# Rewriting the head of the feed-forward input stage: a new order of the split, seed and product steps, and three elementwise operations given to GpSimd

## The chip, the cores and the metric

The kernel runs on one core of one Trainium2 chip. The metric is the device time of one execution in microseconds (us); the median of three runs is compared. A profiled execution of the same program gives the trace from which all rows below are read. In it PE is TensorE (matmul), PEld its weight load, DVE is VectorE, ACT is ScalarE, POOL is GpSimd and SP is SyncE.

## The reference

Two blocks follow one another on 512 tokens of width 1024: a first block (a gated delta rule mixer and a pooling mixer with 256 context tokens), and a second block of two layers. Each layer of the second block is, cut to what matters here:

```
h = h + 0.5 * swiglu(rmsnorm(h, g_ff1), w_ff1_in, w_ff1_out)
h = h + hybrid_mixer(rmsnorm(h, g_mix), ...)
h = h + 0.5 * swiglu(rmsnorm(h, g_ff2), w_ff2_in, w_ff2_out)
h = h + sigmoid(rmsnorm(h, g_ple) @ w_ple_gate) * (p @ w_ple_proj)

def swiglu(x, w_in, w_out):
    a, b = split(x @ w_in, 2)        # w_in: 1024 x 5632
    return (silu(a) * b) @ w_out     # w_out: 2816 x 1024
```

So there are four feed-forwards. The change touches the start of the product `x @ w_in` in each of them.

## The kernel before

Every float32 matmul is made of three matmuls on parts rounded to a shorter format: high part by high part, low part by high part, high part by low part. A high part is made by ScalarE with a copy into the short format, a low part by VectorE with a subtraction. The hidden width of 2816 is cut into 22 tiles of 128; for each tile j there is a pair of weight columns, a (which goes through silu) and b.

The first two pairs (j = 0 and 1) are plain: `project(0)` to `project(3)` are four products of 24 matmuls of 512 columns each, into one bank each. The other 20 pairs (`half_pair`) use a scheme with seven half products instead of eight, with 2 x 2 blocks of x and of the weights: each half product is 12 matmuls of 256 columns. Its inputs are sums of blocks of x, made once per feed-forward (`sum_of(1)` to `sum_of(4)`, tiles `sums`, with `sum_hi` and `sum_lo` for their parts), and differences of weight blocks, made for every pair (`differences`, `second`, `fourth`, then `first_lo`, `second_lo`, `fourth_lo`, `plain_block_lo` for the low parts). TensorE runs in each pair: B11, FIRST, SECOND, the plain block, THIRD, the plain block with sum 4, FOURTH. Some results seed other banks: ScalarE copies B11 to two places (`seed_a`), keeps FIRST aside (`keep_fifth`) and copies the grown a-part into the two b-parts (`seed_b`).

The engines have no planner: each engine's program is an instruction list written by hand, and semaphores are the only links. So a step that waits holds up everything behind it on its engine. The parts of VectorE's list that matter, in the head of each feed-forward (`ff_dve`): sums 1 and 2, `plain_lo(0)` (low part of the weights of `project(2)`), sums 3 and 4, `sum_lo(1)`, `sum_lo(2)`, `plain_lo(1)`, then `first_half_pair`: the differences of pair 2, the reciprocal `rstd` (line 1979, norm factor; in the first feed-forward `first_lo` stands ahead of it, in the others behind it), `scale_plain(0)` (a-part scaled, b-part copied out of its bank), `plain_block_lo`, `second_lo`, `gate(0)`, `sum_lo(3)`, `hidden_lo(0)`, `sum_lo(4)`, `scale_plain(1)`, and the steps of pair 3. After it the loop over pairs 3 to 20 begins, then pair 21.

ScalarE makes the high parts, a square root (`act_std`), and silu; the first silu of a head has to load silu's table first. GpSimd squares and adds the rows of h for the norm (`pool_square`) while the stage ahead of the feed-forward ends, and then waits for the output product of the feed-forward.

In the text the four feed-forwards are heads one to four: head one and three come first in a layer (the layer's x is made by eight `plain_x` copies at their start), two and four follow a mixer.

Of the kernel before, what the change touches and what calls it, by code (L numbers as in the profile page):

```python
# [9 lines left out]
F32 = mybir.dt.float32  # L10
F32R = mybir.dt.float32r
ACT = mybir.ActivationFunctionType
ALU = mybir.AluOpType
# [36 lines left out]
FT = D_FF // 128  # L50
# [10 lines left out]
CREDIT = 2  # L61
# [221 lines left out]
def left(name):  # L283

    return HALF_SEMS[name][1]
# [1631 lines left out]
def transformer_layers(K):  # L1917


    nc, S = K.nc, K.S  # L1920
# [100 lines left out]
    def ff_pe(pe, l, w):  # L2021
        q = norm_index(l, 2 * w)
        f = 2 * l + w
        s0, v0 = K.slab(l, ("ff1in", "ff2in")[w]), K.evic(l, ("ff1in", "ff2in")[w])

        def project(n, bank, xs):
            pe.wait_ge(S.raw_read, s0 + n + 1 + CREDIT)
            if n < 2:
                pe.wait_ge(S.evac, v0 + n + 1)
            else:  # L2030
                pe.wait_ge(S.evac, v0 + CREDIT)
            for k in range(8):
                if xs:
                    pe.wait_ge(S.xg_ready, 8 * q + k + 1)
                last = mm3(pb[bank][:, :], n % 2, k, xgh[:, k, :], xgl[:, k, :], k == 0, k == 7)
            last.then_inc(S.slab_done, 1)
        project(0, 0, True)
        if q > 0:
            pe_sum_squares(pe, q)
        project(1, 1, False)  # L2040
        project(2, 3, False)
        if q == 0:
            pe_sum_squares(pe, q)
            K.final_pe(pe)

        for bank in (2, 5):
            nc.tensor.matmul(pb[bank][:, :], K.identr[:, :], xgh[:, 0, :], start=True, stop=True)
        project(3, 4, False)

        def product(out, hi, lo, x, start=False):  # L2050
            for k in range(4):
# [6 lines left out]
        def half_pair(j, p, first=False, end=False):  # L2058
            n = HALF_PAIRS * f + j - PLAIN_PAIRS

            def sums(i):
                if first:
                    pe.wait_ge(S.suml_ready, left("suml_ready") + 4 * f + i)
                return K.sh[i - 1], K.sl[i - 1]

            def block(i):
                return K.bh[:, i, :], K.bl5[:, i, :]
            pe.wait_ge(S.raw_read, s0 + 2 * j + 1 + CREDIT)
            product(pb[6][:, 0:256], *block(B11), half_x("11"), True).then_inc(S.product_done, 1)
            if first:  # L2070
                pe.wait_ge(S.rstd_ready, q + 1 + CREDIT)
            product(pb[7][:, 0:256], *block(FIRST), sums(1), True).then_inc(S.product_done, 1)

            def second():
                pe.wait_ge(S.diff_ready, left("diff_ready") + 2 * n + 1)
                pe.wait_ge(S.seeded, left("seeded") + 4 * n + 1)
                product(half_out(p, "a_right"), *block(SECOND), sums(2)).then_inc(S.product_done, 1)

            def plain():
                pe.wait_ge(S.raw_read, s0 + 2 * j + 2 + CREDIT)  # L2080
                pe.wait_ge(S.seeded, left("seeded") + 4 * n + 1)
                product(half_out(p, "a_left"), K.bxh[:, 0, :], K.bxl[:, 0, :], half_x("12")).then_inc(S.product_done, 1)
            if first:
                plain()
                second()
            else:
                second()
                plain()
            pe.wait_ge(S.seeded, left("seeded") + 4 * n + 3)
            product(half_out(p, "a_right"), *block(THIRD), sums(3)).then_inc(S.product_done, 1)  # L2090
            if not end:
                product(half_out(p, "b_left"), K.bxh[:, 1, :], K.bxl[:, 1, :], sums(4)).then_inc(S.slab_done, 1)
            pe.wait_ge(S.seeded, left("seeded") + 4 * n + 4)
            pe.wait_ge(S.diff_ready, left("diff_ready") + 2 * n + 2)
            product(half_out(p, "a_right"), *block(FOURTH), half_x("22")).then_inc(S.slab_done, 1)
            if end:
                product(half_out(p, "b_left"), K.bxh[:, 1, :], K.bxl[:, 1, :], sums(4)).then_inc(S.slab_done, 1)
# [26 lines left out]
    def ff_act(act, l, w):  # L2124
# [25 lines left out]
        def silu(j, plain=False):  # L2150
            act.wait_ge(S.evac, v0 + 2 * j + (3 if plain else 4))
            act.wait_ge(S.g_ready, FT * f + j + CREDIT)
            nc.scalar.activation(K.t1[:, :], K.t1[:, :], ACT.Silu).then_inc(S.silu_ready, 1)

        def hidden_hi(j):
            act.wait_ge(S.g_ready, FT * f + j + 1 + CREDIT)
            nc.scalar.activation(hid_h[:, j, :], K.t2[:, :], ACT.Copy).then_inc(S.hidh_ready, 1)
# [15 lines left out]
        def plain_block_hi(j, p):  # L2173
            act.wait_ge(S.slab_done, s0 + 2 * j - 1 + CREDIT)
            nc.scalar.activation(K.bxh[:, :, :], raw_pair[p][:, :].rearrange("p (s c) -> p s c", c=1024)[:, :, 512:1024], ACT.Copy)\
                .then_inc(S.wh_ready, 1)
# [47 lines left out]
        def first_half_pair(j, p):  # L2224

            first_hi(j, p, True)
            plain_block_hi(j, p)
            second_hi(j, True)
            seed_a(j, p)
            silu(0, True)  # L2230
            keep_fifth(j, True)
            sum_hi(4)
            hidden_hi(0)
            fourth_hi(j)
            seed_b(j, p, "b_left", 4)
            silu(1, True)
            seed_b(j, p, "b_right", 5)
            hidden_hi(1)
            first_hi(j + 1, 1 - p)
            second_hi(j + 1)  # L2240
            plain_block_hi(j + 1, 1 - p)
# [7 lines left out]
        if q == 0:  # L2249
            act_std(act, q)  # L2250
            K.final_act(act)
        sum_hi(3)
        first_half_pair(PLAIN_PAIRS, 0)
        with act.Fori(0, HALF_PAIRS // 2 - 1) as i:
            for p in (1, 0):
# [21 lines left out]
    def ff_dve(dve, l, w):  # L2277
# [13 lines left out]
        def sum_of(i):  # L2291

            if i == 1:
                dve.wait_ge(S.plain_ready, left("plain_ready") + 8 * f + 8)
                a, b, op = K.xg[:, 0:4, 256:512], K.xg[:, 4:8, 256:512], ALU.add
            elif i == 3:
                a, b, op = K.xg[:, 0:4, 0:256], K.xg[:, 0:4, 256:512], ALU.subtract
            elif i == 2:
                dve.wait_ge(S.sum_made, left("sum_made") + 4 * f + 1)
                a, b, op = K.sf[:, 0, :, :], K.xg[:, 0:4, 0:256], ALU.subtract  # L2300
            else:
                dve.wait_ge(S.sum_made, left("sum_made") + 4 * f + 2)
                a, b, op = K.xg[:, 4:8, 0:256], K.sf[:, 1, :, :], ALU.subtract
            nc.vector.tensor_tensor(K.sf[:, i - 1, :, :], a, b, op).then_inc(S.sum_made, 1)

        def sum_lo(i):
            dve.wait_ge(S.sumh_ready, left("sumh_ready") + 4 * f + i)
            nc.vector.tensor_tensor(K.sl[i - 1][:, :, :], K.sf[:, i - 1, :, :], K.sh[i - 1][:, :, :].bitcast(F32), ALU.subtract)\
                .then_inc(S.suml_ready, 1)

        def scale_plain(j):
            dve.wait_ge(S.slab_done, s0 + 2 * j + 1 + CREDIT)
            nc.vector.tensor_tensor(K.t1[:, :], pb[3 * j][:, :], rstd[:, :], ALU.mult).then_inc(S.evac, 1)
            dve.wait_ge(S.slab_done, s0 + 2 * j + 2 + CREDIT)
            dve.wait_ge(S.hid_ready, FT * f + j + CREDIT)
            nc.vector.tensor_copy(K.t2[:, :], pb[3 * j + 1][:, :]).then_inc(S.evac, 1)

        def sum_b(j, p, end=False):
            dve.wait_ge(S.slab_done, s0 + 2 * j + (2 if end else 1) + CREDIT)
# [74 lines left out]
        def first_half_pair(j, p):  # L2394

            differences(j, p)
            second(j, p)
            fourth(j, p)
            if q == 0:
                first_lo(j, p)  # L2400
            dve_rstd(dve, q, v0)
            if q > 0:
                first_lo(j, p)
            scale_plain(0)
            plain_block_lo(j, p)
            second_lo(j)
            gate(0)
            sum_lo(3)
            hidden_lo(0)
            sum_lo(4)  # L2410
            scale_plain(1)
            differences(j + 1, 1 - p)
            fourth_lo(j)
            gate(1)
            second(j + 1, 1 - p)
            fourth(j + 1, 1 - p)
            hidden_lo(1)
            first_lo(j + 1, 1 - p)
            second_lo(j + 1)
            sum_b(j, p)  # L2420
            scale_a(j, p)
# [1 line left out]
        sum_of(1)  # L2423
        sum_of(2)
        plain_lo(0)
        sum_of(3)
        sum_of(4)
        sum_lo(1)
        sum_lo(2)
        plain_lo(1)  # L2430
# [51 lines left out]
    def ff_pool(pool, l, w):  # L2482
        q = norm_index(l, 2 * w)
        f = 2 * l + w
        v0, v1 = K.evic(l, ("ff1in", "ff2in")[w]), K.evic(l, ("ff1out", "ff2out")[w])
        pool.wait_ge(S.slab_done, K.slab(l, ("ff1out", "ff2out")[w]) + CREDIT)
        if w == 0:
            forget_pool(pool, l)
        pool_square(pool, q + 1, 0, v1, first=True)
        with pool.Fori(1, 8) as m:  # L2490
            pool_square(pool, q + 1, m, v1 + m)
# [811 lines left out]
```

## Time and profile before

| | |
|---|---|
| runs | 2997.68, 3007.65, 3007.08 us; median 3007.08 us |
| profiled execution | 3003.65 us, of which the span from first to last instruction is 3001.3 us |
| TensorE busy | 2901.6 us (97% of the span) |
| VectorE busy | 2128.3 us (71%) |
| ScalarE busy | 1394.4 us (46%) |
| GpSimd busy | 455.7 us (15%) |
| mean granted TensorE clock | 0.989 of full speed |

The busy times are of single engines and overlap. The 2.35 us between span and the execution's time lie outside all instructions.

### The profile page before, as it was taken

To read this page: it belongs to the slowest core of one execution; us is meant where nothing else is said; L and a number is where in the kernel's file an instruction comes from. 1 tells how busy PE (TensorE), PEld (TensorE's weight loads), DVE (VectorE), ACT (ScalarE), POOL (GpSimd) and SP (SyncE) were. 2 spreads that over 40 slices of the span, in tenths; PEclk is the share of its full clock that TensorE was granted. 3 is DMA by queue.
4 is the path that set the end of the run, shared out by engine and by line. 5 is a ranking of instruction groups with operands and counts; after the bars stand their busy time and mean duration, and the time that the engine had idled before them with its cause. 6 is when DMAs were issued, how large, how long until landed. Compare 5 with 4: busy or idle time off the path is not lost.

```text
span 3001.3 us, 50795 instructions
## 1 busy us (share of the span) xinstructions
PE 2901.6 (97%) x18548; PEld 2497.8 (83%) x18548; DVE 2128.3 (71%) x3193; ACT 1394.4 (46%) x2305; POOL 455.7 (15%) x356
## 2 busy tenths in 40 slices
PE   7999999889999999999999999999999999999998
PEld 3888888777799988777799988799888777899886
DVE  5677676455699745987799745899547886899545
ACT  3645555454366522334456522566323334566322
POOL 0113112184600010000300012100110000200012
PEclk9999999999999999999999999999999999999998
DMA  6212022123222322232323323233223222323322
GB/s 258 64 42 63 24 55 61 34 84 116 98 98 98 105 96 81 93 96 77 99 98 106 107 97 109 72 105 111 88 88 97 94 78 85 105 98 112 106 95 73
DMA packets 97244, 275.09 MB, mean 92 GB/s; under 512 B 35712, under 2 KB 36864, under 8 KB 95760
## 3 DMA queue, kind: packets, MB, share of 16 engines
q1 hardware_dynamic: 94016, 267.89, 27.3%
q10 hardware_dynamic: 2768, 4.25, 0.5%
q8 instruction: 92, 1.51, 0.2%
q0 software_dynamic: 320, 1.05, 0.1%
q14 instruction: 48, 0.39, 0.0%
HBM read 267.88 MB, written 5.28 MB: 91 GB/s over the span
## 4 chain that ended last, share of the span: by engine, by line
PE 84%; DVE 6%; ACT 3%; issue 2%; DMA 0%; ACTq 0%; DVEq 0%; POOL 0%; SPq 0%; POOLq 0%
PE bank L149 16%; PE bank L151 16%; PE bank L150 16%; PE bank L2053 8%; PE bank L2054 8%; PE bank L2055 8%; PE bank L1616 1%; DVE weights_lo L142 1%; ACT weights_hi L137 1%; PE bank L1679 1%; PE bank L1630 1%; PE bank L2544 1%; PE bank L2565 1%; PE bank L2555 1%; DVE short_conv L1152 1%
## 5 line engine op out<-in xcount | busy, mean ns | idle before, releaser
L142 DVE TENSOR_TENSOR weights_lo<-weights_raw,weights_hi 128x1024 fp32r<-128x1024 f32 (+2 forms) x258 | 396.9, 1538 | 326.5 <-ACT weights_hi L137 323.2
L137 ACT ACTIVATE weights_hi<-weights_raw 128x1024 fp32r<-128x1024 f32 (+2 forms) x250 | 285.3, 1141 | 432.1 <-PE bank L151 425.1
L149 PE MATMUL bank<-x_hi,weights_hi 128*128 128x512 f32 x832 | 336.8, 405 | 4.7 <-DVE x_lo L1943 3.0
L151 PE MATMUL bank<-x_hi,weights_lo 128*128 128x512 f32 x832 | 326.4, 392 | 0.0
L150 PE MATMUL bank<-x_lo,weights_hi 128*128 128x512 f32 x832 | 325.3, 391 | 0.0
L2053 PE MATMUL bank<-sum_hi,block_hi 128*128 128x256 f32 x960 | 270.9, 282 | 4.6 <-ACT bank L2205 3.7
L150 PE MATMUL bank<-hidden_lo,weights_hi 128*128 128x512 f32 x704 | 273.9, 389 | 0.0
L149 PE MATMUL bank<-hidden_hi,weights_hi 128*128 128x512 f32 x704 | 273.9, 389 | 0.0
L151 PE MATMUL bank<-hidden_hi,weights_lo 128*128 128x512 f32 x704 | 273.9, 389 | 0.0
L2054 PE MATMUL bank<-sum_lo,block_hi 128*128 128x256 f32 x960 | 270.5, 282 | 0.0
L2055 PE MATMUL bank<-sum_hi,block_lo 128*128 128x256 f32 x960 | 269.2, 280 | 0.0
L149 PE MATMUL bank<-normed_hi,weights_hi 128*128 128x512 f32 (+1 forms) x512 | 196.2, 383 | 10.6 <-ACT grid L1004 7.0
L2053 PE MATMUL bank<-x_hi,block_hi 128*128 128x256 f32 x640 | 181.9, 284 | 13.7 <-DVE block_lo L2357 7.7
L149 PEld LDWEIGHTS bank<-x_hi,weights_hi 128*128 128x128 f32 x832 | 157.2, 189 | 39.3 <-issue 4.9
L150 PE MATMUL bank<-normed_lo,weights_hi 128*128 128x512 f32 (+1 forms) x512 | 188.1, 367 | 0.0
L151 PE MATMUL bank<-normed_hi,weights_lo 128*128 128x512 f32 (+1 forms) x512 | 188.0, 367 | 0.0
L2053 PEld LDWEIGHTS bank<-sum_hi,block_hi 128*128 128x128 f32 x960 | 181.3, 189 | 5.8 <-ACT bank L2205 4.4
L151 PEld LDWEIGHTS bank<-x_hi,weights_lo 128*128 128x128 f32 x832 | 156.8, 188 | 34.2
L150 PEld LDWEIGHTS bank<-x_lo,weights_hi 128*128 128x128 f32 x832 | 157.2, 189 | 31.1 <-issue 1.7
L2055 PEld LDWEIGHTS bank<-sum_hi,block_lo 128*128 128x128 f32 x960 | 181.5, 189 | 0.0
L2054 PEld LDWEIGHTS bank<-sum_lo,block_hi 128*128 128x128 f32 x960 | 181.2, 189 | 0.0
L2055 PE MATMUL bank<-x_hi,block_lo 128*128 128x256 f32 x640 | 180.9, 283 | 0.0
(436 smaller groups left out, 7323.8 us busy)
## 6 DMA issues: line engine op xcount, KB each, us to landing
raw_pair<-w_ff1in SPq DMA_DIRECT2D x42, 1024.0 KB, 4.9
raw_pair<-w_ff2in SPq DMA_DIRECT2D x42, 1024.0 KB, 4.9
weights_raw<-w_mix SPq DMA_DIRECT2D x72, 512.0 KB, 3.5
weights_raw<-w_ff1out SPq DMA_DIRECT2D x32, 704.0 KB, 4.1
weights_raw<-w_ff2out SPq DMA_DIRECT2D x32, 704.0 KB, 4.1
weights_raw<-w_tail SPq DMA_DIRECT2D x42, 512.0 KB, 3.6
mod_weights<-w_mod SPq DMA_DIRECT2D x6, 2048.0 KB, 16.7
weights_raw<-w_dn SPq DMA_DIRECT2D x24, 512.0 KB, 3.7
```

Source lines behind the costliest of these rows:

```text
L137: nc.scalar.activation(K.wh[:, slot, 0:cols], K.raw[:, slot, 0:cols], ACT.Copy).then_inc(S.wh_ready, 1)
L142: nc.vector.tensor_tensor(K.wl[:, slot, 0:cols], K.raw[:, slot, 0:cols], K.wh[:, slot, 0:cols].bitcast(F32), ALU.subtract).then_inc(S.raw_ ...
L149: nc.tensor.matmul(out, K.wh[:, slot, a:b], xh, start=start, stop=False)
L150: nc.tensor.matmul(out, K.wh[:, slot, a:b], xl, start=False, stop=False)
L151: return nc.tensor.matmul(out, K.wl[:, slot, a:b], xh, start=False, stop=stop)
L1152: ins = nc.vector.scalar_tensor_tensor(out=acc[:, base + lo:base + hi], in0=K.hv[i][:, base + lo + k - 2:base + hi + k - 2], scalar=K.wk[: ...
L1616: last = nc.tensor.transpose(pb[turn_bank(i)][:, 128 * q:128 * q + 128], K.e[:, q, t, :], K.ident[:, :])
L1630: last = nc.tensor.matmul(pb[3 + i % 2][own, 64 * q:64 * q + 64], K.bl[t][own, q, :] if i < STEPS_FIRST else K.bt[t][own, q, own], K.dd[ow ...
L1679: last = nc.tensor.matmul(pb[scan_bank(n, d)][:, part(j)], K.e[:, c, t, :], K.rr[:, c, :] if n else K.vs[:, t, j, :], start=True, stop=True)
L2053: nc.tensor.matmul(out, hi[:, a], x[0][:, k, :], start=start and k == 0, stop=False, skip_group_check=True)
L2054: nc.tensor.matmul(out, hi[:, a], x[1][:, k, :], start=False, stop=False, skip_group_check=True)
L2055: last = nc.tensor.matmul(out, lo[:, a], x[0][:, k, :], start=False, stop=(k == 3), skip_group_check=True)
```

## The change

- TensorE: `project(1)` and `project(3)` write banks 4 and 5 in place of 1 and 4, the two matmuls with the identity go to banks 1 and 2, and in the first half pair SECOND comes ahead of the plain block, as in the loop.
- VectorE: the b-part of a plain pair is no longer copied out of its bank; `gate_plain` multiplies it with the silu straight from the bank. The order in the head is new. Sums 3 and 4 and `sum_lo(3)` leave VectorE.
- GpSimd: makes sums 3 and 4 and `sum_lo(3)`, at the start of each feed-forward.
- ScalarE: a silu on one column (`silu_table`) right after `sum_hi(3)`; `silu(0)` ahead of `second_hi`, `silu(1)` and `hidden_hi(0)` ahead of `keep_fifth`, `seed_b` after SECOND and ahead of `fourth_hi`.

```diff
 ff_pe:
-        project(1, 1, False)
+        project(1, 4, False)
         project(2, 3, False)
...
-        for bank in (2, 5):
+        for bank in (1, 2):
             nc.tensor.matmul(pb[bank][:, :], K.identr[:, :], xgh[:, 0, :], start=True, stop=True)
-        project(3, 4, False)
+        project(3, 5, False)
...
-            if first:
-                plain()
-                second()
-            else:
-                second()
-                plain()
+            second()
+            plain()
 ff_act:
+        def silu_table():
+            nc.scalar.activation(K.s5[:, 0:1], K.eps[:, 0:1], ACT.Silu)
...
             first_hi(j, p, True)
             plain_block_hi(j, p)
+            silu(0, True)
             second_hi(j, True)
             seed_a(j, p)
-            silu(0, True)
+            silu(1, True)
+            hidden_hi(0)
             keep_fifth(j, True)
             sum_hi(4)
-            hidden_hi(0)
+            seed_b(j, p, "b_left", 3)
             fourth_hi(j)
-            seed_b(j, p, "b_left", 4)
-            silu(1, True)
+            hidden_hi(1)
             seed_b(j, p, "b_right", 5)
-            hidden_hi(1)
...
         sum_hi(3)
+        silu_table()
         first_half_pair(PLAIN_PAIRS, 0)
 ff_dve:
         def sum_lo(i):
             dve.wait_ge(S.sumh_ready, left("sumh_ready") + 4 * f + i)
+            if i == 4:
+                dve.wait_ge(S.suml_ready, left("suml_ready") + 4 * f + 3)
...
         def scale_plain(j):
             dve.wait_ge(S.slab_done, s0 + 2 * j + 1 + CREDIT)
-            nc.vector.tensor_tensor(K.t1[:, :], pb[3 * j][:, :], rstd[:, :], ALU.mult).then_inc(S.evac, 1)
+            dve.wait_ge(S.g_ready, FT * f + j + CREDIT)
+            nc.vector.tensor_tensor(K.t1[:, :], pb[3 * j][:, :], rstd[:, :], ALU.mult).then_inc(S.evac, 2)
+
+        def gate_plain(j):
             dve.wait_ge(S.slab_done, s0 + 2 * j + 2 + CREDIT)
+            dve.wait_ge(S.silu_ready, FT * f + j + 1 + CREDIT)
             dve.wait_ge(S.hid_ready, FT * f + j + CREDIT)
-            nc.vector.tensor_copy(K.t2[:, :], pb[3 * j + 1][:, :]).then_inc(S.evac, 1)
+            nc.vector.tensor_tensor(K.t2[:, :], pb[4 + j][:, :], K.t1[:, :], ALU.mult).then_inc(S.g_ready, 1)
...
             scale_plain(0)
             plain_block_lo(j, p)
+            gate_plain(0)
+            scale_plain(1)
             second_lo(j)
-            gate(0)
-            sum_lo(3)
             hidden_lo(0)
+            gate_plain(1)
             sum_lo(4)
-            scale_plain(1)
             differences(j + 1, 1 - p)
             fourth_lo(j)
-            gate(1)
+            first_lo(j + 1, 1 - p)
             second(j + 1, 1 - p)
             fourth(j + 1, 1 - p)
             hidden_lo(1)
-            first_lo(j + 1, 1 - p)
             second_lo(j + 1)
...
         plain_lo(0)
-        sum_of(3)
-        sum_of(4)
         sum_lo(1)
         sum_lo(2)
         plain_lo(1)
 ff_pool:
+        pool.wait_ge(S.sum_made, left("sum_made") + 4 * f + 2)
+        nc.gpsimd.tensor_tensor(K.sf[:, 2, :, :], K.xg[:, 0:4, 0:256], K.xg[:, 0:4, 256:512], ALU.subtract).then_inc(S.sum_made, 1)
+        nc.gpsimd.tensor_tensor(K.sf[:, 3, :, :], K.xg[:, 4:8, 0:256], K.sf[:, 1, :, :], ALU.subtract).then_inc(S.sum_made, 1)
+        pool.wait_ge(S.sumh_ready, left("sumh_ready") + 4 * f + 3)
+        pool.wait_ge(S.suml_ready, left("suml_ready") + 4 * f + 2)
+        nc.gpsimd.tensor_tensor(K.sl[2][:, :, :], K.sf[:, 2, :, :], K.sh[2][:, :, :].bitcast(F32), ALU.subtract).then_inc(S.suml_ready, 1)
         pool.wait_ge(S.slab_done, K.slab(l, ("ff1out", "ff2out")[w]) + CREDIT)
```

## Rows read from the trace of the kernel before

**Rows 1.** Busy time by stretch: us, PE, PEld, DVE, ACT, POOL, granted clock, DMA.
```profile
1486.00:1530.00 44.00, 40.13 (x223) 35.04 (x222) 40.15 (x44) 23.73 (x31) 2.66 (x2) 0.96 0.23 77
1534.00:1544.00 10.00, 10.00 (x87) 10.00 (x86) 9.00 (x12) 6.44 (x11) 0.00 (x0) 1.00 0.32 107
```

**Rows 2.** TensorE's waits: whole span, then head one; us in total, times, longest.
```profile
PE bank L2053 <- DVE block_lo L2357: 7.7, 4, 1.9
...
PE bank L2053 <- ACT bank L2195: 0.5, 1, 0.5
```

**Rows 3.** TensorE in order of time, head two: start, us.
```profile
1509.83 0.28 PE L2053 MATMUL bank<-x_hi,block_hi 128*128 128x256 f32 x1
...
1511.25 0.28 PE L2053 MATMUL bank<-sum_hi,block_hi 128*128 128x256 f32 x1
...
1516.56 0.39 PE L2053 MATMUL bank<-sum_hi,block_hi 128*128 128x256 f32 x1 [0.91 <-ACT bank L2205]
...
1524.30 0.39 PE L2053 MATMUL bank<-x_hi,block_hi 128*128 128x256 f32 x1 [1.92 <-DVE block_lo L2357]
```

**Rows 4.** VectorE in order of time, head two.
```profile
1494.01 1.22 DVE L2288 TENSOR_TENSOR weights_lo<-raw_pair,weights_hi 128x1024 fp32r<-128x1024 f32 x1
...
1499.81 1.23 DVE L2288 TENSOR_TENSOR weights_lo<-raw_pair,weights_hi 128x1024 fp32r<-128x1024 f32 x1
1500.95 0.68 DVE L2343 TENSOR_TENSOR differences<-raw_pair 128x512 f32<-128x512 f32 x1
...
1503.60 3.35 DVE L1979 RECIPROCAL rstd<-bank 128x512 f32<-128x512 f32 x1
1506.99 1.23 DVE L2357 TENSOR_TENSOR block_lo<-raw_pair,block_hi 128x1024 fp32r<-128x1024 f32 x1
...
1511.19 1.23 DVE L2367 TENSOR_TENSOR block_lo<-differences,block_hi 128x1024 fp32r<-128x1024 f32 x1 [0.65 <-ACT block_hi L2185]
```

**Rows 5.** ScalarE in order of time, head two.
```profile
1512.05 1.28 ACT L2153 ACT_TABLE_LOAD   x1
```

**Rows 6.** GpSimd, then VectorE, in order of time, ahead of head two.
```profile
1482.44 1.04 POOL L1958 TENSOR_TENSOR squares<-h 128x512 f32 x1 [1.54 <-DVE h L2942]
1483.56 1.62 POOL L1960 TENSOR_TENSOR square_sum<-square_sum,squares 128x512 f32<-128x512 f32 x1
...
1483.95 2.31 DVE L142 TENSOR_TENSOR weights_lo<-weights_raw,weights_hi 128x1024 fp32r<-128x1024 f32 x1
```

**Rows 7.** GpSimd, then VectorE, in order of time, before head one.
```profile
789.52 1.30 POOL L1907 TENSOR_TENSOR first_square_sum<-first_square_sum,squares 128x512 f32<-128x512 f32 x1
...
789.62 0.75 DVE L1348 SCALAR_TENSOR_TENSOR h<-bank,modulation,h 128x512 f32<-128x512 f32 x1 [1.07 <-PE bank L151]
```

**Rows 8.** Instruction groups of GpSimd, shapes apart: busy us, mean ns.
```profile
L1835 POOL TENSOR_TENSOR values<-values,key_norm 128x1536 f32<-128x1536 f32 x4 | 14.7, 3672 | 67.7 <-DVE small_inverse L1240 67.7
...
L1838 POOL TENSOR_TENSOR decayed_keys<-decayed_keys,tail_by_square 128x1536 f32<-128x1536 f32 x4 | 11.0, 2761 | 0.0
```

**Rows 9.** VectorE in order of time, head one.
```profile
814.79 2.33 DVE L2304 TENSOR_TENSOR sums<-plain_x,sums 128x1024 f32<-128x1024 f32 x1
...
819.32 1.21 DVE L2288 TENSOR_TENSOR weights_lo<-raw_pair,weights_hi 128x1024 fp32r<-128x1024 f32 x1
...
824.62 3.35 DVE L1979 RECIPROCAL rstd<-bank 128x512 f32<-128x512 f32 x1
```

**Rows 10.** TensorE in order of time, head one.
```profile
842.24 0.39 PE L2053 MATMUL bank<-x_hi,block_hi 128*128 128x256 f32 x1 [1.92 <-DVE block_lo L2357]
```

**Rows 11.** Busy time by stretch, columns as in the first group.
```profile
595.00:600.00 5.00, 2.67 (x6) 2.15 (x7) 2.28 (x5) 4.13 (x9) 3.32 (x4) 0.50 0.51 161
600.00:605.00 5.00, 5.00 (x17) 3.97 (x16) 1.48 (x1) 1.71 (x3) 3.84 (x3) 0.70 0.32 105
...
1525.00:1530.00 5.00, 5.00 (x33) 5.00 (x33) 5.00 (x8) 1.72 (x4) 0.00 (x0) 0.70 0.18 38
...
2615.00:2620.00 5.00, 3.20 (x15) 3.20 (x16) 5.00 (x7) 3.50 (x6) 0.00 (x0) 0.68 0.00 0
```

More of the change, by code:

```diff
@@ L2295, in sum_of @@
                 a, b, op = K.xg[:, 0:4, 256:512], K.xg[:, 4:8, 256:512], ALU.add
-            elif i == 3:
-                a, b, op = K.xg[:, 0:4, 0:256], K.xg[:, 0:4, 256:512], ALU.subtract
-            elif i == 2:
+            else:
                 dve.wait_ge(S.sum_made, left("sum_made") + 4 * f + 1)
                 a, b, op = K.sf[:, 0, :, :], K.xg[:, 0:4, 0:256], ALU.subtract
-            else:
-                dve.wait_ge(S.sum_made, left("sum_made") + 4 * f + 2)
-                a, b, op = K.xg[:, 4:8, 0:256], K.sf[:, 1, :, :], ALU.subtract
             nc.vector.tensor_tensor(K.sf[:, i - 1, :, :], a, b, op).then_inc(S.sum_made, 1)
```

## The prediction

> **What bounds the kernel now.** I read the busy times by stretch first. In the loop of half pairs TensorE is busy all of the time and VectorE 9.00 of 10 us; in head two TensorE has 40.13 of 44 us and VectorE 40.15 [rows 1]. So only the heads have something to give, and there the two engines share the bound. The waits of TensorE name who ends its gaps: the largest group, four times 1.9 us, waits for the low part of pair 3's first weight blocks, once in each head [rows 2]. The order of time on TensorE gives the price of a head. A half product lasts 1511.25 - 1509.83 = 1.42 us, so the seven of a pair would take 9.94; from B11 of pair 2 to B11 of pair 3 it took 1524.30 - 1509.83 = 14.47 [rows 3]. Each head thus loses 4.53 us between those two points. Four heads make 18 us, 0.6% of the span: even a perfect repair is small.
>
> Last I read VectorE ahead of that loss. From `plain_lo(1)` at 1499.81 it goes without a gap through differences, reciprocal and `first_lo`, and `first_lo` (1506.99 plus 1.23) is 1.6 us ahead of TensorE's B11 [rows 3, 4]. That 1.6 us is all the room VectorE has there.
>
> **What the change removes.** VectorE loses, in each head, two sums and one low part of 128x1024 (a 1.14 us step each: 1499.81 to 1500.95 is one [rows 4]) and two copies. The new order is the loop's: SECOND is waited for first, `first_lo(3)` comes earlier. The silu table load of 1.28 us [rows 5] leaves the path to the first gate. It moves behind `sum_hi(3)`. In heads two to four ScalarE then waits for `project(2)` anyway, which covers it; in head one it ends before the work that I find late below, so it costs nothing there either. The bank moves cost nothing: the same matmuls to other, free banks. No DMA is added, and SP waits for nothing new; pair 3's weights are asked for some 2 us later, behind `plain_lo(1)`, and needed only by the differences of pair 3, some 15 us after that, so that is covered too.
>
> **What it adds: three GpSimd operations of 128x1024 per head.** The trace has none of this size. Two thirds of the 128x1536 rows give 1.84 and 2.45 us [rows 8]; twice the 128x512 addition of 1.30 gives 2.60 [rows 7]. I take 2.4, because the dearer 1536 row and the addition have two different input tiles, as these do, and keep 1.84 and 2.60 as bounds.
>
> The Trainium skill prices this from another side. Its GPSIMD Engine Reference, section 3.1, has an addition of 2048 columns at 4497 ns, and section 4.1 advises VectorE for such work; half of it is an estimate of 2.25 us. The rows here lie on both sides of that, and by it the sum below would be 0.45 us smaller per head.
>
> What matters more is what a GpSimd operation does to VectorE. Ahead of head two GpSimd began an addition at 1483.56 and ended it at 1485.18. VectorE began a 128x1024 subtraction at 1483.95, and it took 2.31 us instead of 1.23 [rows 4, 6]: it stood still until 1483.95 + 1.08 = 1485.03, 0.14 before GpSimd's end. And GpSimd's addition took 1.62 instead of 1.30, having stood behind the VectorE operation ahead. So the two take turns, for whole instructions. It isn't so for a VectorE operation with one input in a PSUM bank: one ran beside a GpSimd addition in 0.75 us, and the addition in its 1.30 [rows 7]. The differences, sums and low parts here all have two SBUF inputs.
>
> **Head two, step by step**, on the old trace's clock. A VectorE instruction behind a GpSimd one starts 0.14 us before its end, and the other way round; the time in which GpSimd wakes up lies inside these waits.
> - `plain_lo(0)` runs 1494.01 to 1495.23. GpSimd is released by sum 2 and takes 1495.09 to 1497.49 for sum 3.
> - `sum_lo(1)` is issued at 1495.15 and waits to 1497.35, end 1498.57. GpSimd's sum 4: 1498.43 to 1500.83. `sum_lo(2)` waits to 1500.69, end 1501.91.
> - `plain_lo(1)` follows at 1501.83, end 1503.05. `project(3)` needs it only at about 1504.5: covered, by `project(2)`.
> - `sum_lo(2)` releases GpSimd's `sum_lo(3)`: 1502.91 to 1505.31. The first difference waits to 1505.17, where it was at 1500.95: 4.22 later. That is three waits of 2.2 less the two sums removed.
>
> From there nothing slows VectorE, but it is 4.22 late and had 1.6 of room. The reciprocal moves to 1507.82, `first_lo` to 1511.21, end 1512.43.
> - TensorE's B11 starts at 1512.5, 2.65 late. With 0.1 for the first matmul after a stall, B11 and FIRST end at 1515.44.
> - VectorE: `scale_plain(0)` 1512.35, `plain_block_lo` 1512.95, `gate_plain(0)` 1514.09 (its silu ends at 1513.8, with the table there), `scale_plain(1)` 1514.81, `second_lo` 1515.41 to 1516.64. SECOND at 1516.68, a stall of 1.24.
> - Then five products, 7.2 us, to 1523.9. Their seeds and low parts are each ready 0.7 us or more ahead. `first_lo(3)` hangs on ScalarE's last seed (after THIRD, 1521.2) and ends at 1523.85: B11 of pair 3 at 1523.93, against 1524.30. Gain 0.37.
> - In pair 3 VectorE is behind. After `first_lo(3)` come second, fourth, `hidden_lo`, `second_lo` (end 1526.92, needed 1526.87), two scalings and `plain_block_lo` (end 1529.26, needed 1528.5). Stalls with refills: 1.2. After that the loop's 1 us of room per pair [rows 1] takes up the rest.
>
> So head two, and head four like it, come out 1.2 - 0.37 = 0.83 us slower. Head three has the same rhythm, but its pair 3 stalled before already, as head one's did, by 0.5 plus a refill of 0.1 for a seed [rows 2]: 0.83 - 0.57 = 0.26 slower.
>
> **Head one** starts with GpSimd still in the square sums; VectorE's fourth sum took 2.33 us at 814.79 for that [rows 9]. `sum_lo(1)` and `sum_lo(2)` take the places of sums 3 and 4, to 817.12. Then it goes in turns: GpSimd's sum 3 to 819.38, `plain_lo(1)` at 819.24 as before (819.32), sum 4 to 822.72, one difference, `sum_lo(3)` 823.12 to 825.52, the other differences, `first_lo` at 827.43, the reciprocal at 828.57 instead of 824.62. B11 starts at 828.7, FIRST, which needs the bank that the reciprocal reads, at 831.97, SECOND at 836.29; as in head two B11 of pair 3 follows 7.25 later, at 843.54, against 842.24 [rows 10]. That is 1.30 later, with pair 3's 1.2 less 0.57: 1.93 slower.
>
> **Sum.** 1.93 + 0.83 + 0.26 + 0.83 = 3.85 us slower. TensorE's clock stays out of it: in heads two and four it fell from 2.4 to 1.2 GHz right after the gaps, which costs 5 x 0.30 = 1.5 us in each [rows 11], and with gaps of about the same sum I keep two such falls. The profiled execution took 3003.65 us, its span of 3001.3 and 2.35 around it; so 3007.5. That execution lies 3.4 below the median of 3007.08 and inside the runs (2997.68 to 3007.65), so I give it for the median too. Against 3007, 0.5% is 15 us; about what a measurement of this kernel can tell from no change.
>
> Bounds. With 1.84 per operation each head gets up to 3 x 0.56 = 1.7 us back, 6.7 in all: 2.9 faster. With 2.60 it is 2.4 more: 6.3 slower. Clock falls in no head or in all four: 3 less or 3 more. The forecast's own range is 2997.8 to 3013.
>
> **The rivals.**
> - *GpSimd's work is free.* If the three operations ran beside VectorE, the reciprocal stays at 1503.60, `second_lo` at 1511.19 is in time, all seven products run without a gap to 1519.77: 4.53 gained, 1.2 lost in pair 3, so 3.3 in heads two and four, 3.9 in three. In head one the table load of 1.28 and its small silu then do stand ahead of `first_lo`, and 0.5 is left. Sum 11.0, with both clock falls gone 14: 2989.7 to 2992.7. For it speaks the room on GpSimd; against it the turns in every overlap I read [rows 6, 9]. Chance 0.10.
> - *The clock falls for longer, and the kernel is slower.* The gaps ahead of B11 and SECOND come at the end of a stretch with TensorE full. Where TensorE waited much, the clock stayed low for 7 us and more: 5 x 0.50 + 5 x 0.30 = 4.0 us lost [rows 11]. With 5 us lost in all four heads instead of 1.5 in two, 17 are added to the 3.85: 3024. It decides from about 3.6 us a head. Against it: TensorE is full again after the gaps here, and heads one and three had no fall. Chance 0.05.
> - *The table is not kept:* a copy between `silu_table` and silu loads another one, and 1.28 comes back ahead of the gate. Copies already run between the square root's load and silu's without a load. `gate_plain(0)` would come 1.0 later, SECOND too: 4 us more, 3011.5. Chance 0.03; within 0.5%.
>
> Chances: forecast 0.82, the three rivals 0.10, 0.05 and 0.03. Of the first rival about half, and a little of the scatter of runs, is faster by over 0.5%: 0.07. Slower 0.05. Same 0.88. The range goes from the upper end of the first rival to the forecast's end: 2992 to 3013.
>
> **What would show it.** In the changed trace: GpSimd's sums at 2 to 5 us with the wait in them; `sum_lo(1)`, `sum_lo(2)` and the first difference in each head at over 3 us; the reciprocal about 4 us later against the head's start; a TensorE wait of 2 to 3 us for `block_lo` of line 2357 ahead of the first B11, and one of about 1.2 ahead of SECOND, where the four waits of 1.9 were. The prediction is wrong if VectorE's operations keep 1.22 us beside GpSimd's, if the wait at B11 is missing, or if the clock by stretch is low for more than 5 us in a head.

## The result, and the profile after

The changed kernel takes 3013.66 us (median of 13 runs, 3009.74 to 3016.56); the kernel before took 3004.33 us beside it (13 runs). The ratio is 1.0032, 95% interval 1.0025 to 1.004: 9.3 us slower, where the prediction's sum was 3.85. That is inside the 0.5% which the prediction called no change, but its 3007.5 is 6.2 too low, and the median lies 0.66 above the range. GpSimd's hold on VectorE was read rightly; in pair 3 the prediction followed the wrong engine, and its term for the stall there was too small. The profiled execution has a span of 3012.1 us, 10.8 more than before.

TensorE's waits (us in total, times, longest):

```profile
PE bank L2053 <- ACT bank L2194: 9.6, 4, 2.4
PE bank L2053 <- DVE block_lo L2358: 9.3, 4, 2.5
...
PE bank L2053 <- DVE block_lo L2368: 4.0, 2, 2.8
...
PE bank L2053 <- DVE rstd L1979: 1.5, 1, 1.5
```

The four waits of 1.9 us for pair 3's low part [rows 2] are gone. In their place stand four of 2.3 us on average for `block_lo` of line 2358 ahead of B11 of pair 2, as forecast, and four of 2.4 us on ScalarE's line 2194, `seed_a`, which were not. Head two on TensorE and VectorE, in order of time (start, duration, and in brackets the idle time ahead and what ended it):

```profile
1517.38 0.39 PE L2053 MATMUL bank<-x_hi,block_hi 128*128 128x256 f32 x1 [2.46 <-DVE block_lo L2358]
...
1521.67 0.39 PE L2053 MATMUL bank<-sum_hi,block_hi 128*128 128x256 f32 x1 [1.19 <-DVE block_lo L2368]
...
1528.88 0.38 PE L2053 MATMUL bank<-x_hi,block_hi 128*128 128x256 f32 x1
...
1534.37 0.39 PE L2053 MATMUL bank<-sum_hi,block_hi 128*128 128x256 f32 x1 [2.39 <-ACT bank L2194]
```

```profile
1496.49 1.21 DVE L2299 TENSOR_TENSOR sums<-plain_x 128x1024 f32<-128x1024 f32 x1
...
1501.33 5.47 DVE L2305 TENSOR_TENSOR sum_lo<-sums,sum_hi 128x1024 fp32r<-128x1024 f32 x2 [1.23 <-ACT sum_hi L2144]
...
1507.86 2.88 DVE L2344 TENSOR_TENSOR differences<-raw_pair 128x512 f32<-128x512 f32 x1
...
1512.71 3.35 DVE L1979 RECIPROCAL rstd<-bank 128x512 f32<-128x512 f32 x1
1516.10 1.23 DVE L2358 TENSOR_TENSOR block_lo<-raw_pair,block_hi 128x1024 fp32r<-128x1024 f32 x1
...
1518.97 0.68 DVE L2317 TENSOR_TENSOR t<-bank,t 128x512 f32<-128x512 f32 x1
...
1520.40 1.22 DVE L2368 TENSOR_TENSOR block_lo<-differences,block_hi 128x1024 fp32r<-128x1024 f32 x1
...
1530.68 1.22 DVE L2368 TENSOR_TENSOR block_lo<-differences,block_hi 128x1024 fp32r<-128x1024 f32 x1
...
1532.41 0.68 DVE L2327 TENSOR_TENSOR t<-bank,rstd 128x512 f32<-128x512 f32 x1
1533.01 1.21 DVE L2363 TENSOR_TENSOR plain_block_lo<-raw_pair,plain_block_hi 128x1024 fp32r<-128x1024 f32 x1
```

GpSimd in the same head, then ScalarE, with the table load that stood at 1512.05 [rows 5] and what follows VectorE's 1532.41:

```profile
1499.04 3.33 POOL L2485 TENSOR_TENSOR sums<-plain_x 128x1024 f32<-128x1024 f32 x1 [3.56 <-DVE sums L2299]
1502.32 3.40 POOL L2486 TENSOR_TENSOR sums<-plain_x,sums 128x1024 f32<-128x1024 f32 x1
1506.95 3.24 POOL L2489 TENSOR_TENSOR sum_lo<-sums,sum_hi 128x1024 fp32r<-128x1024 f32 x1 [1.23 <-DVE sum_lo L2305]
```

```profile
1505.66 1.28 ACT L2152 ACT_TABLE_LOAD   x1
...
1533.20 0.63 ACT L2149 ACTIVATE t<-t 128x512 f32<-128x512 f32 x1 [1.20 <-DVE t L2327]
1533.74 0.58 ACT L2194 ACTIVATE bank<-bank 128x512 f32<-128x512 f32 x1
```

The head begins 4.87 us later than in the trace before (`plain_lo(0)` 1498.88 against 1494.01 [rows 4]). With that taken off, the prediction's steps stand beside the trace like this:

| Head two, clock of the trace before | Predicted | Trace |
|---|---|---|
| GpSimd's sum 3, sum 4, low part end | 1497.49, 1500.83, 1505.31 | 1497.50, 1500.85, 1505.32 |
| Reciprocal begins | 1507.82 | 1507.84 |
| `first_lo` begins | 1511.21 | 1511.23 |
| B11 of pair 2, and its stall | 1512.5, 2.65 | 1512.51, 2.46 |
| SECOND of pair 2, and its stall | 1516.68, 1.24 | 1516.80, 1.19 |
| B11 of pair 3 | 1523.93 | 1524.01 |
| `second_lo` of pair 3 ends | 1526.92 | 1527.03 |
| Stall at SECOND of pair 3 | part of 1.2 for the whole pair | 2.39 |

Down to the last line every step is met within 0.12 us (the stall at B11 within 0.2). `second_lo` of pair 3 is there in time, and TensorE waits on for another 2.4 us: for `seed_a(3)`, 1533.74. ScalarE has it behind `silu(2)`, 1533.20, and that waits for `scale_a(2)`, VectorE's 1532.41, the sixth operation behind `first_lo(3)`.

Head one, where GpSimd began in the square sums and the fourth sum had been held before [rows 9], on TensorE:

```profile
830.41 0.36 PE L2053 MATMUL bank<-x_hi,block_hi 128*128 128x256 f32 x1 [2.06 <-DVE block_lo L2358]
...
833.58 0.39 PE L2053 MATMUL bank<-sum_hi,block_hi 128*128 128x256 f32 x1 [1.52 <-DVE rstd L1979]
...
838.05 0.39 PE L2053 MATMUL bank<-sum_hi,block_hi 128*128 128x256 f32 x1 [2.79 <-DVE block_lo L2368]
...
850.77 0.39 PE L2053 MATMUL bank<-sum_hi,block_hi 128*128 128x256 f32 x1 [2.40 <-ACT bank L2194]
```

It begins 1.59 us later than before (first sum of x 809.92 against 808.33). On the old clock B11, FIRST and SECOND stand at 828.82, 831.99 and 836.46; the prediction had 828.7, 831.97 and 836.29. Here too the step that it had not is the last, 2.40 us on line 2194 where the old head waited 0.5 [rows 2].

What each head cost, from VectorE's first sum of x to its last `hidden_lo` of that feed-forward, comes from two starts per head (before, head two: 1491.62 and 1718.41). The heads make 9.69 of the 10.8 us between the two spans. A fall is a stretch behind one of the head's gaps in which the granted clock went from 2.4 to 1.2 GHz for some 3 us:

| | Head one | two | three | four | Sum | Falls |
|---|---|---|---|---|---|---|
| Before, us | 227.22 | 226.79 | 226.13 | 226.85 | | 0, 1, 0, 1 |
| After, less before | +3.36 | +0.84 | +3.10 | +2.39 | +9.69 | 0, 0, 2, 2 |
| Predicted | +1.93 | +0.83 | +0.26 | +0.83 | +3.85 | as before |

The clock by stretch, after, in head two (first two rows) and at the same points of head three (columns as in [rows 1]):

```profile
1515.00:1520.00 5.00, 2.62 (x22) 2.63 (x23) 4.83 (x6) 2.04 (x3) 0.00 (x0) 1.00 0.00 0
...
1530.00:1535.00 5.00, 2.61 (x22) 2.41 (x22) 5.00 (x8) 3.42 (x6) 0.00 (x0) 1.00 0.00 0
```

```profile
1925.00:1930.00 5.00, 2.67 (x14) 2.13 (x13) 4.96 (x4) 0.92 (x2) 0.00 (x0) 0.88 0.00 0
1930.00:1935.00 5.00, 5.00 (x36) 5.00 (x36) 4.45 (x7) 4.04 (x8) 0.00 (x0) 0.78 0.64 211
...
1945.00:1950.00 5.00, 4.45 (x24) 4.45 (x25) 4.80 (x8) 2.55 (x6) 0.00 (x0) 0.66 0.64 209
```

Head two kept 2.4 GHz through all of its gaps; head three fell twice. The two falls came out at 229.23 against 227.63, only 1.6 us: the first one's slow products filled the wait at SECOND that stands behind them anyway (line 2368 is waited for twice above, in heads one and two, not four times).

### The profile page after: what moved, and what is told of

It is laid out like the page before. It is cut to its first block, busy times and chain, and to the rows that moved or that the text cites. A ratio compares the mean times of both kernels' runs of the same rounds, so it can differ in the third digit from the quotient of the medians.

```text
span 3012.1 us, 50799 instructions
## 1 busy us (share of the span) xinstructions
PE 2908.2 (97%) x18548; PEld 2504.2 (83%) x18548; DVE 2136.9 (71%) x3173; ACT 1396.3 (46%) x2309; POOL 493.4 (16%) x368
## 4 chain that ended last, share of the span: by engine, by line
PE 45%; DVE 3%; ACT 1%; issue 1%; ACTq 0%; DVEq 0%
PE bank L149 8%; PE bank L151 8%; PE bank L150 8%; PE bank L2053 7%; PE bank L2054 6%; PE bank L2055 6%; PE bank L2548 0%; PE bank L2569 0%; PE bank L2559 0%; ACT weights_hi L137 0%; DVE weights_lo L142 0%; DVE sum_lo L2305 0%; DVE rstd L1979 0%; DVE x_lo L1943 0%; DVE block_lo L2358 0%
## 5 line engine op out<-in xcount | busy, mean ns | idle before, releaser
L2053 PE MATMUL bank<-x_hi,plain_block_hi 128*128 128x256 f32 x640 | 180.5, 282 | 0.0
```

Of the source, the lines that this page charges most:

```text
L2053: nc.tensor.matmul(out, hi[:, a], x[0][:, k, :], start=start and k == 0, stop=False, skip_group_check=True)
```

## The experiments

Ratios are of each kernel to the kernel before, timed beside it; the last columns come from one profiled execution of each kernel: heads one to four of its profile against those of before, in us, and the falls.

| Kernel | Median, us | Ratio | 95% interval | Heads | Falls |
|---|---|---|---|---|---|
| Changed kernel | 3013.66 | 1.0032 | 1.0025 to 1.004 | +3.36, +0.84, +3.10, +2.39 | 0, 0, 2, 2 |
| e1 order alone | 3002.02 | 0.9995 | 0.9986 to 1.0005 | +3.97, -2.67, -0.85, -1.07 | 2, 0, 0, 1 |
| e2 GpSimd alone | 3016.62 | 1.0045 | 1.003 to 1.006 | +3.97, +3.05, +3.18, +2.71 | 0, 2, 1, 1 |
| e3 after, seed first | 3002.58 | 0.9993 | 0.9984 to 1.0002 | +1.79, -0.60, +0.07, -0.70 | 0, 1, 1, 1 |
| e4 after, low part later | 3006.57 | 1.0009 | 1.0 to 1.0017 | +4.17, +0.13, -0.63, +0.09 | 2, 1, 0, 1 |
| e5 order alone, seed first | 2993.59 | 0.9971 | 0.9961 to 0.9981 | +0.88, -4.20, -3.34, -4.17 | 1, 0, 0, 0 |
| e6 low part later, seed first | 2996.21 | 0.9978 | 0.9968 to 0.9987 | +1.13, -2.91, -2.18, -2.97 | 1, 0, 0, 0 |
| e7 before, seed first | 2998.86 | 0.9989 | 0.998 to 0.9998 | -0.74, -0.02, -0.45, +0.04 | 0, 1, 0, 1 |
| e8 as e5, one low part on GpSimd | 2993.34 | 0.9963 | 0.9949 to 0.9976 | +1.50, -4.86, -4.04, -4.90 | 1, 0, 0, 0 |
| e9 as e5, head one reordered | 2991.02 | 0.9959 | 0.9946 to 0.9971 | +0.14, -4.18, -3.26, -4.18 | 1, 0, 0, 0 |
| e10 after, no `silu_table` | 3013.09 | 1.0033 | 1.0021 to 1.0044 | +4.70, +2.46, +3.10, +0.80 | 1, 2, 2, 0 |
| e11 as e5, head one reordered again | 2986.98 | 0.9945 | 0.9931 to 0.996 | -2.28, -4.21, -3.31, -4.18 | 0, 0, 0, 0 |

**The two halves of the change, each alone.** e1 is the changed kernel with all sums on VectorE:

```diff
         plain_lo(0)
+        sum_of(3)
+        sum_of(4)
         sum_lo(1)
...
+            sum_lo(3)
             sum_lo(4)
             differences(j + 1, 1 - p)
```

with the three GpSimd instructions and their waits gone. 

> The new head, with sums 3 and 4 back on VectorE behind plain_lo(0) and the low part of sum 3 on VectorE ahead of that of sum 4. Theory (each GpSimd operation of 128x1024 holds VectorE for 2.2 us, and pair 3 stalls because its seed_a stands behind silu(2)): the reciprocal is back where it was before the change, B11 of pair 2 has no stall, B11 of pair 3 comes about 4.5 us earlier than before the change, the stall of 2.4 us at SECOND of pair 3 stays. That is 2 to 3 us a head: 2995 us, 2990 to 3000, about 9 faster than before. Rival (the new order is what costs, GpSimd's operations do little): as the changed kernel, 3013 plus or minus 3.

e2 is the kernel before, its head's order kept, with the three operations on GpSimd as in the change:

```diff
         plain_lo(0)
-        sum_of(3)
-        sum_of(4)
         sum_lo(1)
...
             gate(0)
-            sum_lo(3)
             hidden_lo(0)
```

> The kernel before with its old head, and only the two sums and the low part moved to GpSimd. Theory: VectorE's first difference comes 4.2 us late in each head, B11 of pair 2 stalls 2.6 us, and of this 1.14 comes back where the low part of sum 3 is gone; about 3 us a head, 3016 us, 3012 to 3020. Rival (the order costs, GpSimd does not): 3004 plus or minus 3, or a few us faster for the work taken off VectorE.

e2 came as the theory had it: 1.0045, and TensorE waits eight times for a low part of a first block, in pairs 2 and 3 of each head, where it waited four times for 1.9 us [rows 2]:

```profile
PE bank L2053 <- DVE block_lo L2354: 17.0, 8, 2.5
```

e1 was a miss in size: 0.9995 where 0.997 was expected, though not the rival's 1.003. In head two it did what the theory says: the reciprocal lies 11.98 us behind the first sum, as before, and the head, with no fall, is 3.51 us shorter than in the changed kernel (224.12 against 227.63). Head one ate the gain:

```profile
826.12 0.39 PE L2053 MATMUL bank<-sum_hi,block_hi 128*128 128x256 f32 x1 [1.39 <-DVE rstd L1979]
...
830.58 0.38 PE L2053 MATMUL bank<-sum_hi,block_hi 128*128 128x256 f32 x1 [2.78 <-DVE block_lo L2371]
...
844.81 0.39 PE L2053 MATMUL bank<-sum_hi,block_hi 128*128 128x256 f32 x1 [2.40 <-ACT bank L2194]
```

SECOND, which the new order asks for ahead of `plain()`, waits 2.78 us there, because `second_lo` comes behind reciprocal, two scalings, `plain_block_lo` and a gate; and both this gap and that of pair 3 were followed by a fall. So in the new order's head two, with no fall in either kernel, GpSimd's three operations cost 3.5 us; in the whole kernel they cost some 11 us (1.0032 against 0.9995). The new order by itself is worth nothing that was measured.

**The stall in pair 3.** e3 is the changed kernel with one line moved in ScalarE's loop of half pairs:

```diff
             fourth_hi(j)
+            seed_a(j, p)
             silu(j - 1)
-            seed_a(j, p)
             keep_fifth(j)
```

> The changed kernel, with seed_a(j) ahead of silu(j-1) in the loop of half pairs on ScalarE; nothing else. Theory (SECOND of pair 3 waits for seed_a(3), which waits behind silu(2) for scale_a(2) on VectorE): the stall of 2.4 us is gone, VectorE's low parts then end last with about 1.0 us of stalls, so some 1.4 us a head: 3008 us, 3003 to 3010. Rival (as the prediction had it, VectorE's second_lo and plain_block_lo of pair 3 are what is late, and the seed only looks so): less than 1.5 us in all, 3012 to 3014.

```profile
PE bank L2053 <- ACT bank L2194: 2.2, 4, 0.6
```

```profile
1529.40 0.57 ACT L2194 ACTIVATE bank<-bank 128x512 f32<-128x512 f32 x1
1530.70 0.63 ACT L2149 ACTIVATE t<-t 128x512 f32<-128x512 f32 x1 [0.72 <-DVE t L2327]
```

`seed_a` is out 1.3 us ahead of silu, the stall at SECOND fell from 2.4 to 0.55, and VectorE's low parts don't take its place. The kernel is 11 us faster than the changed one, more than the theory had. Head one, with no fall in either kernel, shows the stall's price: 1.57 us. Head two lost 1.44, although it has a fall now that it had not in the changed kernel; heads three and four lost 3.0 and 3.1, since the second fall of the clock went with the gap that stood ahead of it. In heads without a fall the same edit took 1.53 off e1 (head two, 224.12 to 222.59 in e5) and 1.55 off e4 (head three, 225.50 to 223.95 in e6). Head three of e1 lost 2.49, but it began, at 1899.81, in a fall of the stage ahead that ended only at 1900.3; e5's began 1.9 us behind the end of such a fall.

The same edit on the order alone is e5. 

> The new head with all sums on VectorE (as in the run of the order alone) and seed_a(j) ahead of silu(j-1). Theory: the stall of 2.4 us at SECOND of pair 3 is the order's, in every kernel with the new head, and goes with this edit here as it did beside GpSimd's operations (1.5 us a head, and up to 1.5 more where the clock fell behind that gap): 3002 less 6 to 11, so 2992, 2989 to 2997. Rival (the seed's edit only made good what GpSimd had delayed): 3000 to 3003.

It took 2993.6, as expected. On the kernel before, it is e7. 

> The kernel before, with seed_a(j) ahead of silu(j-1); nothing else. Theory: the old head stalls at SECOND of pair 3 by 0.5 us in two of its four heads only, since first_lo(3) is late there and B11 with it; 1 to 2 us faster, 3003, 3000 to 3005. Rival (the seed's place is worth 2 us or more in any head): 2996.

Its profile gained what the theory said (0.74 and 0.45 us, heads one and three); the median of 2998.86 lies below the expected range: it gained 3.3, and the interval reaches from 0.6 to 6, so the size is not settled by the times. The stall is the new order's, then: the old head came to pair 3 late enough to hide it.

**GpSimd's hold on VectorE.** e4 is the changed kernel with one wait more, ahead of GpSimd's third operation:

```diff
         pool.wait_ge(S.suml_ready, left("suml_ready") + 4 * f + 2)
+        pool.wait_ge(S.diff_made, left("diff_made") + 4 * HALF_PAIRS * f + 4)
```

> The changed kernel, where GpSimd begins the low part of sum 3 only when all four differences of pair 2 are made, so beside VectorE's reciprocal, which has one SBUF input and writes a PSUM bank. Theory: the first difference takes 0.7 instead of 2.88 us, the reciprocal keeps its 3.35 us, everything behind it comes 2.2 us earlier, and B11 of pair 2 stalls 0.3 instead of 2.5: 3005 us, 3002 to 3008. Rival (GpSimd holds VectorE whatever it runs, so that the wait only moves to the reciprocal): 3013 plus or minus 2.

```profile
1506.93 0.68 DVE L2344 TENSOR_TENSOR differences<-raw_pair 128x512 f32<-128x512 f32 x1
...
1509.58 3.35 DVE L1979 RECIPROCAL rstd<-bank 128x512 f32<-128x512 f32 x1
```

```profile
1509.83 2.40 POOL L2490 TENSOR_TENSOR sum_lo<-sums,sum_hi 128x1024 fp32r<-128x1024 f32 x1 [5.05 <-DVE difference_last L2354]
```

The first difference takes 0.68 us instead of 2.88, and behind it reciprocal and low part run side by side, each at its own price: 3.35 us as before, and 2.40. Head three, with no fall, is 2.13 us shorter than the changed kernel's head two. So the wait moves nowhere; the VectorE operations that stood still beside GpSimd's in these rows all have two SBUF inputs. The reciprocal has none: it reads a PSUM bank (`rstd<-bank`) and writes SBUF, not the other way round, as the expectation has it. One SBUF tile beside a PSUM bank is the case of the 0.75 us in [rows 7]. The Trainium skill says as much: SBUF — State Buffer, "Who interferes with whom", lets a VectorE instruction with at most one SBUF input, outside the 2-port performance modes, run free of GpSimd, and the two cases agree with it. The 2.40 us is also an undisturbed row for this size, the value that the prediction took.

e6 joins e4 and e3. 

> The changed kernel with both of its mends: GpSimd's low part of sum 3 beside the reciprocal, and seed_a first. Theory: the two stalls are separate, so the two gains add: 3013.7 less about 7 and less 9 to 11; 2996, 2993 to 3000. Rival (VectorE is the bound of the head, and what the earlier reciprocal gave is not to be had a second time): 3000 to 3003.

2996.2: the two gains add. e8 asks whether unblocked work on GpSimd is worth anything; it is e5 with the low part of sum 3 alone on GpSimd, at e4's place:

```diff
+        pool.wait_ge(S.diff_made, left("diff_made") + 4 * HALF_PAIRS * f + 4)
...
+        nc.gpsimd.tensor_tensor(K.sl[2][:, :, :], K.sf[:, 2, :, :], K.sh[2][:, :, :].bitcast(F32), ALU.subtract).then_inc(S.suml_ready, 1)
...
-            sum_lo(3)
             sum_lo(4)
```

> The new head with seed_a first, sums 3 and 4 on VectorE, and GpSimd with the low part of sum 3 alone, begun when all four differences of pair 2 are made, so beside the reciprocal in heads two to four. Theory: VectorE is held nowhere there, but its 1.14 us come out of a stretch of pair 2 in which first_lo(3) waits for a seed anyway, so nothing is gained; in head one the operation meets first_lo and holds it 2 us. So 0 to 3 slower than the same with all on VectorE (2993.6): 2995, 2992 to 2998. Rival (any work taken off VectorE in a head comes back as time once it is not held): 1.1 us in three heads, 2990.

0.9963 against e5's 0.9971, intervals overlapping. The profile puts heads two to four 0.66 to 0.73 us below e5's and head one 0.62 above: so heads two to four gained, where the theory had nothing, but less than the 1.14 us that VectorE was relieved of. In head one `first_lo` took 1.81 us instead of 1.23: held 0.6 us, not the 2 us expected.

**The table load.** e10 is the changed kernel without the early load:

```diff
         sum_hi(3)
-        silu_table()
         first_half_pair(PLAIN_PAIRS, 0)
```

> The changed kernel without silu_table: the load of silu's table comes back with silu(0). Theory: gate_plain(0), and second_lo and SECOND behind it, come 1.0 us later in each head; 4 us slower than the changed kernel, or up to 3 more or less with the clock: 3017, 3014 to 3021. Rival (the load is hidden either way): 3012 to 3015.

My theory fell, the rival stood. The time alone, 3013.09 us and 1.0033, is too close to both to tell; the rows tell. ScalarE's and VectorE's in head two:

```profile
1508.78 1.04 ACT L2174 ACTIVATE plain_block_hi<-raw_pair 128x1024 fp32r<-128x1024 f32 x1
1509.84 1.28 ACT L2149 ACT_TABLE_LOAD   x1
1514.39 0.63 ACT L2149 ACTIVATE t<-t 128x512 f32<-128x512 f32 x1 [3.27 <-DVE t L2310]
```

```profile
1492.92 1.21 DVE L2298 TENSOR_TENSOR sums<-plain_x 128x1024 f32<-128x1024 f32 x1
...
1515.40 0.68 DVE L2316 TENSOR_TENSOR t<-bank,t 128x512 f32<-128x512 f32 x1
...
1516.83 1.22 DVE L2367 TENSOR_TENSOR block_lo<-differences,block_hi 128x1024 fp32r<-128x1024 f32 x1
```

The load begins at 1509.84, as soon as ScalarE has come to silu, and only then silu waits 3.27 us for VectorE's scaling. Load and wait overlap; `gate_plain(0)` and `second_lo` begin 22.48 and 23.91 us behind the first sum of x, to the hundredth as in the changed kernel. So the extra instruction bought nothing in this kernel: with silu in its new place in the list, behind `plain_block_hi`, the load lies in a wait anyway.

**Head one.** e9 is e5 with another order in head one alone, on ScalarE and VectorE:

```diff
             plain_block_hi(j, p)
+            if q == 0:
+                second_hi(j, True)
+                silu_table()
             silu(0, True)
...
             if q > 0:
                 first_lo(j, p)
+            else:
+                second_lo(j)
+                plain_block_lo(j, p)
             scale_plain(0)
```

where `q == 0` is head one; the four steps leave their old places there. 

> The new head with all sums on VectorE, seed_a first, and in head one alone second_lo and plain_block_lo right behind the reciprocal, second_hi ahead of silu(0), and the table load behind plain_block_hi. Theory: head one loses its stall of 2.8 us at SECOND, and about 1 of the 1.4 at FIRST; 3 to 4 us less than without these three moves: 2988, 2984 to 2993. Rival (VectorE is the bound of head one through pair 3, so that the work only comes later): within 1.5 of that kernel, 2991 to 2993.

```profile
832.79 0.36 PE L2053 MATMUL bank<-sum_hi,block_hi 128*128 128x256 f32 x1 [2.50 <-issue]
...
837.83 0.36 PE L2053 MATMUL bank<-sum_hi,block_hi 128*128 128x256 f32 x1 [1.97 <-DVE sum_lo L2313]
```

```profile
831.58 0.63 ACT L2149 ACTIVATE t<-t 128x512 f32<-128x512 f32 x1 [1.59 <-DVE t L2319]
832.12 0.58 ACT L2194 ACTIVATE bank<-bank 128x512 f32<-128x512 f32 x1
```

The stall only changed its reason: SECOND still waited 2.50 us ("issue": nothing the profile can name), and it begins 0.09 us after the end of `seed_a`, which stood behind `silu(0)`: the same oversight again. The low part of sum 3 then was 1.97 late. The profile's head one gained 0.74 us, not the 3 to 4 expected; the medians differ by 2.6, and the intervals overlap. e11 has a third order for head one. The diff shows head one's list alone, against e5; `silu_table` leaves its place behind `sum_hi(3)` there:

```diff
             plain_block_hi(j, p)
+            second_hi(j, True)
+            silu_table()
+            seed_a(j, p)
             silu(0, True)
-            second_hi(j, True)
-            seed_a(j, p)
-            silu(1, True)
             hidden_hi(0)
             keep_fifth(j, True)
-            sum_hi(4)
             seed_b(j, p, "b_left", 3)
+            sum_hi(4)
+            silu(1, True)
...
             scale_plain(0)
+            second_lo(j)
             plain_block_lo(j, p)
             gate_plain(0)
             scale_plain(1)
-            second_lo(j)
-            hidden_lo(0)
-            gate_plain(1)
             sum_lo(3)
+            hidden_lo(0)
             sum_lo(4)
+            gate_plain(1)
```

> The new head with all sums on VectorE and seed_a first, and in head one alone second_lo behind scale_plain(0), the low parts of sums 3 and 4 ahead of gate_plain(1), and on ScalarE second_hi, the table load and seed_a ahead of silu(0), the fifth product's copy and the b_left seed ahead of silu(1). Theory: the stall of 2.8 us at SECOND of head one shrinks to 0.4 and nothing of the order of 2 us takes its place at THIRD: 2 to 3 us less than without (2993.6), and one clock fall less: 2990, 2987 to 2992. Rival (head one is bound by VectorE's sum of work, so that the stall turns up at a later product): 2992 to 2995.

```profile
826.65 0.36 PE L2053 MATMUL bank<-sum_hi,block_hi 128*128 128x256 f32 x1 [0.29 <-DVE block_lo L2383]
...
830.38 0.36 PE L2053 MATMUL bank<-sum_hi,block_hi 128*128 128x256 f32 x1 [0.67 <-DVE sum_lo L2320]
...
834.52 0.36 PE L2053 MATMUL bank<-x_hi,block_hi 128*128 128x256 f32 x1 [0.82 <-DVE block_lo L2388]
...
839.82 0.39 PE L2053 MATMUL bank<-sum_hi,block_hi 128*128 128x256 f32 x1 [0.54 <-ACT bank L2194]
```

No gap in head one's half pairs is over 0.82 us now, no head shows a fall, and the kernel takes 2986.98 us, ratio 0.9945 (0.9931 to 0.996): 16 us faster than the kernel before, with GpSimd doing none of this work. It is the fastest version measured.

## Why the prediction was right and wrong, point by point

- **GpSimd and VectorE take turns; the reciprocal comes 4.22 late.** Right, to 0.02 us (table above). e2 and e4 show the hold from both sides.
- **B11 of pair 2 2.65 late, SECOND 1.24, B11 of pair 3 0.37 earlier.** Right within 0.2.
- **"In pair 3 VectorE is behind ... Stalls with refills: 1.2."** This step failed. VectorE's operations are where it put them, but it followed only VectorE into pair 3. `seed_a(3)` on ScalarE stands behind `silu(2)`, and that waits for `scale_a(2)`, the sixth operation behind `first_lo(3)` on VectorE. The stall at SECOND alone is 2.4 us in each head. Head one, with no fall before or after, is 1.43 us longer than forecast (3.36 against 1.93), and e3, which takes the seed out from behind silu, gives 1.57 back there: +1.79, close to the forecast. In heads that no fall touches in either kernel the edit is worth 1.53 to 1.57 (head two of e1 and e5, head three of e4 and e6, head one of e3). Four times 1.5 makes 6.0. The hint stood in the rows: the old head's 0.5 at the same place was ScalarE's seed [rows 2], and I let the new stall swallow it without asking for the new time of that seed.
- **The clock, two falls as before.** Wrong in place, nearly right in sum. Head two lost its fall (1.5 less), head three got two (1.6 more), head four a second (0.1 more): about +0.2. With 6.0 and 3.85 that makes 10.0; the heads show 9.69. This is one profiled execution of each kernel; where the falls lie in the others is not known.
- **The rival "GpSimd's work is free".** Ruled out: VectorE was held in every head. Its price of 11 to 14 us was not tested as such. In e1, where nothing holds VectorE but it makes the sums itself, the kernel is no faster than before, because the seed's stall and head one's SECOND take what the earlier steps give; so the price was very likely too high.
- **The rival "the clock falls for longer".** Not so: no fall in a head lasted longer than before, and the falls weigh 1.6 us for two.
- **The rival "the table is not kept".** It was kept. That its loss would cost 4 us was wrong: in e10 `gate_plain(0)` and `second_lo` keep their places. (The ratios alone, 1.0033 against 1.0032, leave some 4 us open.)

Left open: why like gaps brought falls in heads three and four of the changed kernel's profile and none in heads one and two. In e11, with no gap of the half pairs over 0.82 us, no head had a fall; what picks the heads isn't known.

## What to carry to other kernels

When work moves and a later instruction comes late, follow every producer of the next one, through each engine's list: the stall is set by the one that ends last, and here that was a copy on an engine that the change had hardly touched, queued behind an activation that waited for somebody else. Put a copy that frees TensorE ahead of work that waits for a slower engine; without that line the rewritten head was worth nothing measurable (e1), with it some 9 us (e5). And work given to GpSimd was no relief for VectorE while VectorE's operation had two SBUF inputs: start it beside one that reads PSUM, as the reciprocal does here.

## What the hardware showed that was not expected

- An activation table's load did not wait for what its activation waited for: 1509.84 against 1514.39 in e10, and in all four heads the activation waited 3.3 us more behind its load. The Trainium skill (ScalarE: Activation LUTs, "What ACT_TABLE_LOAD costs") gives the load 1283 ns, which the 1.28 us agrees with; that it can run ahead of the wait is what the trace adds.
- A fall of TensorE's clock behind a gap can be nearly free: two falls in one head cost 1.6 us, where one in a head of e1 cost 1.66 (head four 225.78, head two 224.12). The first one's slow products ran into the next wait: SECOND's 1.19 us in head two is gone in heads three and four.
- Equal heads of one execution, with the same gap of 2.46 us at B11 in head two and in head four, differ by two falls.
